# Expert weights in 16 KB runs and five places, with the guest projection's results kept in memory

### What does this kernel compute?

```python
# first block, mixture: top 4 of 32 experts for each token
logits = h @ router_w + router_b
for e in experts:                        # 8 MB + 4 MB of weights each
    u = h[of e] @ w_mlp1[e] + b_mlp1[e]  # 2048 columns
    glu, lin = min(u[::2], 7), clip(u[1::2], -7, 7)
    y = (glu * sigmoid(1.702 * glu) * (lin + 1)) @ w_mlp2[e] + b_mlp2[e]
    x = x + gate_of_mod * weight[e] * y
# second block, first layer
p  = modulate(x, sh1, sc1)   @ w_in      # needs the first block
pc = modulate(ctx, sh1c, sc1c) @ w_in    # does not: this is the "guest projection"
```

### What does the change do?

A piece is now 2 MB: 16 KB contiguous in memory for each partition, four rows of a w_mlp2 matrix or two pieces' worth of w_mlp1. Two steps share two pieces. The loop has five places of 16 KB per partition in place of eight of 8 KB, and a sixth piece is loaded ahead of the loop into room that the guest projection takes over later. SyncE issues the loads for freed places after every second step. ScalarE copies the guest results to two small buffers; SyncE stores them to memory, and the second block loads them. The refill behind the loop waits for the last step; before, it waited for the step two before that one. The counters start without the lead of 6, and the counted loop runs from 0.

```diff
-MOE_PLACES, MOE_EXTRA, LEAD = 8, 4, 6
+MOE_PLACES, MOE_FIRST, MOE_PIECES = 5, 6, 12
...
+        self.dram["kept_tok"] = nc.dram_tensor("kept_tok", (P, 2, TOKW), F32, kind="Internal").ap()
+        self.dram["kept_feat"] = nc.dram_tensor("kept_feat", (P, 5, S), F32, kind="Internal").ap()
...
-                for j in range(2):
-                    self.moe_load(sp, j, j % 2, 0)
+                self.moe_load(sp, 0, 0, 0)
...
             self.moe_more += [self.sb("moe_ring", [P, 2, KC * CW], ctx=moe) for _ in range(2)]
-            self.norm_out_project(lambda sp: [self.moe_load(sp, j, j % 2, 0) for j in range(2, 6)])
+            self.norm_out_project(lambda sp: [self.moe_load(sp, j, j % 2, 0) for j in (1, 2)])
...
+            self.guest_room = self.sb("guest_room", [P, 2, KC * CW], ctx=ctx)
+            self.guest_out = self.sb("guest_out", [P, 2, 2, SPAN], ctx=ctx)
+            self.guest_kept = self.counter("guest_kept")
             self.first_place = self.sb("moe_first_place", [P, 2, 2], ctx=ctx)
-            self.rms_modulate("norm2_g", 3, 4, lambda sp: [self.moe_load(sp, j, j % 2, 0) for j in (6, 7)])
+            self.rms_modulate("norm2_g", 3, 4, lambda sp: self.moe_load(sp, 3, 1, 0))
...
+                x = turn - 5
+                if x in taken_at:
+                    kind, i, *_ = plan[x]
+                    sp.wait_ge(taken.sem, taken.at(taken_at[x]))
+                    src = out[:, nth[x] % 2, :, :]
+                    if kind == "tok":
+                        dst = self.dram["kept_tok"][:, :, SPAN * i:SPAN * i + SPAN]
+                    else:
+                        src, dst = src[0:plan[x][4], 0, 0:S], self.dram["kept_feat"][0:plan[x][4], i, :]
+                    sp.dma_start(dst, src).then_inc(kept.sem, 16)
...
+                    if nth[x] >= 2:
+                        act.wait_ge(kept.sem, 16 * (nth[x] - 1))
                     for t, b in enumerate(outs(x)):
                         if kind == "tok":
-                            op = nc.scalar.copy(tok_c[:, t, SPAN * i:SPAN * i + SPAN], self.bank[b][:, :])
+                            op = nc.scalar.copy(out[:, nth[x] % 2, t, :], self.bank[b][:, :])
                         else:
-                            op = nc.scalar.copy(feat[i], self.bank[b][0:plan[x][4], 0:S])
+                            op = nc.scalar.copy(out[0:plan[x][4], nth[x] % 2, 0, 0:S], self.bank[b][0:plan[x][4], 0:S])
...
     def moe_spot(self, i, j):
 
-        if isinstance(i, int) and i == 0 and j < MOE_PLACES:
-            return (j if j < MOE_PLACES // 2 else MOE_PLACES // 2 + j), 16
-        return (j + 4) % MOE_PLACES, i * 48 + 16 * ((j + 4) // MOE_PLACES)
+        if not isinstance(i, int):
+            place = (MOE_PLACES - 1, 0, 1, 2)[j % 4]
+            before = len([g for g in range(MOE_PIECES * ROUNDS) if self.moe_spot(g // MOE_PIECES, g % MOE_PIECES)[0] == place])
+            return place, (i - ROUNDS) * 48 + 16 * (before + j // 4 + 1)
+        g = MOE_PIECES * i + j
+        if g < MOE_FIRST:
+            return (0, 1, 2, MOE_PLACES, 3, 4)[g], 16
+        return (g - MOE_FIRST) % MOE_PLACES, 16 * ((g - MOE_FIRST) // MOE_PLACES + 2)
+
+    def moe_next(self, g):
+
+        return {0: 6, 1: 7, 2: 8, 3: None, 4: 9, 5: 10}.get(g, g + MOE_PLACES)
 
     def moe_place(self, x):
 
-        own, shared = MOE_PLACES // 2, MOE_PLACES
-        if x < own:
-            return self.moe_more[x // 2][:, x % 2, :]
-        if x < shared:
-            return self.ring[:, x - own, :, :].rearrange("p a b -> p (a b)")
-        return self.moe_more[2][:, x - shared, :] if x < shared + 2 else self.tokens[0][:, x - shared - 2, :]
+        if x < 3:
+            return self.moe_more[x][:, :, :].rearrange("p a b -> p (a b)")
+        if x < MOE_PLACES:
+            return self.ring[:, 2 * x - 6:2 * x - 4, :, :].rearrange("p a b c -> p (a b c)")
+        return self.guest_room[:, :, :].rearrange("p a b -> p (a b)")
 
     def moe_load(self, sp, j, expert, i):
 
         own, place = bass.ds(expert, 1), self.moe_spot(i, j)[0]
-        if j < 2 * KC:
-            w = self.dram["w_mlp1"][0].rearrange("e (c p r) n -> e c r p n", p=P, r=2)[own, j // 4, j // 2 % 2, :, :]
+        if j < KC:
+            w = self.dram["w_mlp1"][0].rearrange("e (c p r) n -> e c p (r n)", p=P, r=2)[own, j // 2, :, :]
         else:
-            w = self.dram["w_mlp2"][0].rearrange("e (c p r s) n -> e c r p (s n)", p=P, r=2, s=2)[own, (j - 16) // 4, j // 2 % 2, :, :]
+            w = self.dram["w_mlp2"][0].rearrange("e (c p r) n -> e c p (r n)", p=P, r=4)[own, (j - KC) // 2, :, :]
         sp.dma_start(self.moe_place(place), w.rearrange("e p n -> (e p) n")).then_inc(self.moe_landed[place], 16)
...
-            for j in range(MOE_PLACES, MOE_PLACES + SLOTS):
-                counter, value = self.free_at[self.n_moe - SLOTS + j - MOE_PLACES]
-                sp.wait_ge(counter.sem, value)
+            for j in (4, 5):
+                for half in range(2):
+                    counter, value = self.free_at[self.n_moe - SLOTS + 2 * (j - 4) + half]
+                    sp.wait_ge(counter.sem, value)
                 self.moe_load(sp, j, j % 2, 0)
...
                 def up(i, tiles, kk):
 
-                    step_landed(i, kk)
+                    if kk % 2 == 0:
+                        step_landed(i, kk // 2)
                     for o in range(4):
                         for c, n_cols, m in tiles:
                             mm = nc.tensor.matmul(u_bank[o][c:c + n_cols, :], x[:, kk, c:c + n_cols],
-                                                  piece(i, 2 * kk + m)[:, 512 * o:512 * o + 512],
+                                                  piece(i, kk // 2 * 2 + m)[:, 2 * D * (kk % 2) + 512 * o:2 * D * (kk % 2) + 512 * o + 512],
                                                   start=False, stop=(kk == ups - 1), skip_group_check=True)
                     mm.then_inc(halves_done.sem, 1)
 
                 def down(i, tiles, part):
 
-                    step_landed(i, ups + part)
+                    if part % 2 == 0:
+                        step_landed(i, (ups + part) // 2)
                     for r in range(2):
                         for o in range(2):
                             for c, n_cols, m in tiles:
-                                at = D * r + 512 * o
+                                at = D * (2 * (part % 2) + r) + 512 * o
                                 mm = nc.tensor.matmul(y_bank[o][c:c + n_cols, :], hid[:, 2 * part + r, c:c + n_cols],
-                                                      piece(i, 2 * (ups + part) + m)[:, at:at + 512],
+                                                      piece(i, KC + part // 2 * 2 + m)[:, at:at + 512],
                                                       start=(part == 0 and r == 0), stop=(part == 3 and r == 1),
...
             def _(sp):
-                def load_step(i, step, experts_of):
-
-                    sp.wait_ge(halves_done.sem, i * steps + (LEAD + step - 3))
-                    for j in (2 * step, 2 * step + 1):
-                        self.moe_load(sp, j, experts_of[j % 2], i)
-
-                def first_step(step):
-
-                    sp.wait_ge(halves_done.sem, LEAD + step - 5)
-                    for j in (2 * step, 2 * step + 1):
-                        self.moe_load(sp, j, j % 2, 0)
-
                 def rounds():
                     own = {0: range(FIXED)}
-                    for i in range(ROUNDS):
-                        for turn in range(TURNS):
-                            if turn in STEP_TURNS:
-                                nth = i * steps + STEP_TURNS.index(turn)
-                                if nth < 2:
-                                    first_step(nth + 6)
-                                at, step = (nth + 4) // steps, (nth + 4) % steps
-                                if nth >= 4 and at < ROUNDS:
-                                    if at not in own:
-                                        if at == FIXED // 2:
-                                            sp.wait_ge(self.items_ready.sem, self.items_ready.at(1))
-                                        own[at] = [expert_of(sp, at * 2 + m) for m in range(2)]
-                                    load_step(at, step, own[at])
-                            yield
+                    for nth in range(ROUNDS * TURNS):
+                        if nth % TURNS in STEP_TURNS:
+                            done = nth // TURNS * steps + STEP_TURNS.index(nth % TURNS) + 1
+                            if done % 2 == 0:
+                                sp.wait_ge(halves_done.sem, done)
+                                for g in (self.moe_next(done - 2), self.moe_next(done - 1)):
+                                    if g and g < MOE_PIECES * ROUNDS:
+                                        at, j = g // MOE_PIECES, g % MOE_PIECES
+                                        if at not in own:
+                                            if at == FIXED // 2:
```

(121 more changed lines are left out.)

### What did one profiled run look like?

How to read it: one execution, slowest core, us unless ns; L and a number is a source line. 1 busy time by engine, 2 the same in 40 slices (tenths; PEclk the granted TensorE clock), 3 DMA queues, 4 the chain that set the end, 5 groups by cost and what they waited for, 6 DMA issues and landing times. The chain is left out here.

```text
span 2391.3 us, 32696 instructions
## 1 busy us (share of the span) xinstructions
PE 2260.6 (95%) x13332; PEld 1425.4 (60%) x13332; DVE 961.1 (40%) x1734; ACT 661.7 (28%) x1062; POOL 117.1 (5%) x136
## 2 busy tenths in 40 slices
PE   7999999999999999999989988999999999989998
PEld 4866443334344444444447554678888878458997
DVE  3455322221122122221236665644344454656664
ACT  3343211110111111111034554342121253454333
POOL 0200000000000000000000041200000100111001
PEclk9999999999999999999999999999999999999999
DMA  9577799999999999999995444232332324445652
GB/s 347 159 290 271 293 414 417 420 419 420 415 413 412 420 418 419 419 419 418 420 359 190 141 142 151 78 89 79 106 106 78 107 79 146 156 145 142 177 180 84
DMA packets 238644, 619.29 MB, mean 259 GB/s; under 512 B 13696, under 2 KB 165248, under 8 KB 180000
## 3 DMA queue, kind: packets, MB, share of 16 engines
q1 hardware_dynamic: 238496, 617.21, 68.6%
HBM read 614.01 MB, written 1.05 MB: 257 GB/s over the span
## 5 line engine op out<-in xcount | busy, mean ns | idle before, releaser
L2219 PE MATMUL banks<-moe_ring,moe_x 128*64 128x512 f32 (+1 forms) x1296 | 233.7, 595 | 12.8 <-DMA moe_ring<-in_w_mlp 12.8
L2859 PE MATMUL banks<-ff_xhi,ff_whi 128*128 128x512 f32 (+1 forms) x704 | 238.7, 339 | 7.1 <-DVE ff_xlo L2755 6.4
L2859 PE MATMUL banks<-ff_xhi,ff_wlo 128*128 128x512 f32 (+1 forms) x704 | 237.6, 338 | 0.0
L2859 PE MATMUL banks<-ff_xlo,ff_whi 128*128 128x512 f32 (+1 forms) x704 | 237.5, 337 | 0.0
L2219 PE MATMUL banks<-ring,moe_x 128*64 128x512 f32 (+1 forms) x1248 | 219.8, 595 | 0.2 <-DMA ring<-in_w_mlp 0.2
L548 DVE TENSOR_TENSOR ff_wlo<-ring,ff_whi 128x2048 fp32r<-128x2048 f32 (+2 forms) x72 | 152.1, 2112 | 97.3 <-ACT ff_whi L539 94.9
L2463 DVE SCALAR_TENSOR_TENSOR res<-banks,mod,res 128x256 f32<-128x256 f32 x136 | 59.6, 480 | 276.8 <-PE banks L2240 266.6
L2219 PEld LDWEIGHTS banks<-moe_ring,moe_x 128*64 128x64 f32 (+1 forms) x1296 | 71.7, 126 | 156.9 <-issue 155.7
L539 ACT CAST ff_whi<-ring 128x2048 fp32r<-128x2048 f32 (+2 forms) x72 | 126.8, 1761 | 124.8 <-PE banks L2891 118.3
L2219 PEld LDWEIGHTS banks<-ring,moe_x 128*64 128x64 f32 (+1 forms) x1248 | 66.8, 126 | 142.3 <-issue 142.2
L2859 PEld LDWEIGHTS banks<-ff_xhi,ff_whi 128*128 128x128 f32 x704 | 134.3, 191 | 24.0 <-DVE ff_xlo L2755 6.2
(11 more groups left out here) (479 smaller groups left out, 3750.1 us busy)
## 6 DMA issues: line engine op xcount, KB each, us to landing
moe_ring<-in_w_mlp SPq DMA_DIRECT2D x194, 1024.0 KB, 12.6
ring<-in_w_mlp SPq DMA_DIRECT2D x188, 1024.0 KB, 11.3
ring<-in_w_ada SPq DMA_DIRECT2D x64, 1024.0 KB, 5.0
ring<-in_w_ffn_in SPq DMA_DIRECT2D x88, 512.0 KB, 5.1
ring<-in_w_in SPq DMA_DIRECT2D x60, 512.0 KB, 4.9
ring<-in_w_out SPq DMA_DIRECT2D x24, 512.0 KB, 4.6
ring<-in_w_ffn_out SPq DMA_DIRECT2D x32, 384.0 KB, 3.2
front<-in_w_ada SPq DMA_DIRECT2D x8, 1024.0 KB, 15.3
```

The costliest lines, as they stand in the source:

```text
L2219: mm = nc.tensor.matmul(u_bank[o][c:c + n_cols, :], x[:, kk, c:c + n_cols], piece(i, 2 * kk + m)[:, 512 * o:512 * o + 512], start=False, s ...
L2859: mm = nc.tensor.matmul(bank[:, 0:width], w[:, k, :], xp[:, k, :], start=(k == 0 and term == 0), stop=(k == KC - 1 and term == 2))
```

### How long did it take before?

| | |
|---|---|
| median of 3 | 2391.82 us (2386.54 to 2393.46) |
| profiled execution | 2393.04 us, span 2391.3 us |
| TensorE matmuls busy | 2260.6 us (95%) |
| VectorE / ScalarE busy | 961.1 / 661.7 us |
| DMA | 619.29 MB in 238644 packets, mean 259 GB/s |
| loads of expert weights | 382 in the two rings of places, 1024 KB each |
| their median time from issue to landing | 12.6 us (moe_ring), 11.3 us (ring) |
| granted clock, mean | 0.986 |

### What was predicted before the run?

The prediction took the expert loop's DMA engines as saturated and TensorE as almost full, with matmuls setting the pace beyond about 13 us of gain. Sum: 2391.8 - 9 + 2 + 0.5, about 2385 us, range 2374 to 2399 us.

### What happened to the run time?

The edit cost 1.4% of the run time.

The changed kernel took 2424.52 us (median; 2424.0 to 2425.68) against 2391.04 us: a ratio of 1.0143, interval 1.0125 to 1.016, so 33.5 us slower. The profiled execution has a span of 2422.3 us against 2391.3 us.

What follows compares the result with a forecast made beforehand.

Steps and rivals of the forecast that it cites:

- Faster transfers give back 9 of at most 13 us: Expert loop: 16 KB runs assumed to bring 1 to 2% more bandwidth; 9 us credited of about 13 us waiting for weights.
- The coarser handover costs nothing in the sum: Expert loop: the sum 2391.8 - 9 + 2 + 0.5 us held no term for landing and releasing by pairs of steps.
- The refill for the second block comes 7 us later and costs 2 us: Behind the loop: ring refill waits for the last step, 7 us later; cost 1 to 3 us, taken as 2.
- Stores and loads of the guest results cost 0 to 1 us: Guest results' stores and loads go beside other work in a DMA share under 1; 0 to 1 us.
- The change leaves the wait for the copy of moe_y alone: Expert loop: TensorE's 17.7 us of waiting for the copy of moe_y stay as they are.
- It ends slower if the coarser places cost more, 1 us in each of 16 pairs, about 2410 us: Expert loop: TensorE waits 1 us more per pair, no bandwidth gained, late refill added: about 2410 us; slower by over 0.3%: 0.18.

### Why was the prediction wrong?

**What made the kernel slower.** TensorE waited for expert weights: 44 us in the changed kernel's loop, 13 us before, and for about 16 us after such waits it worked at the lower of its two granted clock levels. The new places are handed over in lumps of two steps, and the handover stops altogether before the last pair. Three costs make up the 34.9 us by which the loop grew (926.6 to 961.5 us in the profiled executions, from the copy of y that ends the first pair to the one that ends the last). First, at the end of the unrolled pairs SyncE still waits for the end of the fifteenth pair although it has nothing left to request there, and the counted loop uses only four of the five places: the DMA engines stood idle for 13 us and TensorE then waited 11.7 us. With the last pair unrolled like the rest and all five places kept, the loop was 14.7 us shorter (the median 11.7 us); which share is the wait's and which the fifth place's is open. Second, two steps share 4 MB: TensorE waits until all of it is down and gives none back before both steps are done. With 8 KB runs, waiting and releasing by single steps in the same 80 KB per partition made the loop 16.0 us shorter (ratio 1.0085 to 1.0018). Third, 4.9 us of the loop remain. The stores of the guest results, added to the kernel before with two more turns of its guest projection, cost 7.1 us of its loop (ratio 1.0017), and in the changed kernel two pairs in which a store of 512 KB falls are 4.9 and 7.1 us longer than before; with single steps the waits for the guest results' two small buffers were 3.7 us of the remainder. How the 4.9 us divide between stores and buffers is open. The sum is 14.7 + 16.0 + 4.9 us, less the 0.7 us that the 16 KB runs gained; each term is the difference of two profiled executions in a row of changes, so that it closes is no proof of the single terms.

**Faster transfers give back 9 of at most 13 us: failed.** The bound of 13 us is what TensorE waited for weights before, and the packets did become faster: 611 ns for 16 KB against 312 ns for 8 KB, 2%, where 1 to 2% was assumed. But nothing came of it: from 600 to 1000 us the windows showed 413 GB/s where before they showed 417. Exchanging the 16 KB runs for 8 KB runs, with the last pair unrolled and all else kept, changed the loop by 0.7 us and left the 413 GB/s as they were; giving places back and waiting by single steps changed it by 16.0 us. In this arrangement the handover of places set the pace, not the packets. The step credited a rate and did not ask whether the rate could be used.

**The coarser handover costs nothing in the sum: failed.** The sum had the terms -9, +2 and +0.5 us and none for waiting and releasing by pairs of steps, nor for the passage into the counted loop. The first measured 16.0 us, the second 14.7 us. These two terms, with the 9 us that did not come, are the miss.

The Trainium skill, page DMA: Bandwidth & Descriptors, section Bandwidth, puts the ceiling of the 16 ports through which the DMA engines reach SBUF at about 435 GB/s. The 414 to 420 GB/s of the loop before are over 95% of that, so by this figure hardly 5% was left to win by any length of run (an estimate). The same section names a lower limit of about 358 GB/s on the side of HBM; the rates measured here lie above it, so it did not bind in this kernel. The same page of the Trainium skill, section Rules for kernel authors, asks for 128 partitions and at least 1 MiB per DMA. Loads of 1 MB and of 2 MB both satisfy that, and both moved 413 GB/s.

**The refill for the second block comes 7 us later and costs 2 us: too high.** It did move. Here are its ten issues in the changed kernel, with the last pair's copies and the first split of the next stage:

```profile
1266.89 6.32 SPq L435 DMA_DIRECT2D ring<-in_w_in  x10
1266.90 1.07 ACT L2403 COPY moe_y<-banks 128x512 f32<-128x512 f32 x2 [11.43 <-PE banks L2251]
...
1273.70 1.90 ACT L542 CAST pr_whi<-ring 128x2048 fp32r<-128x2048 f32 x1 [4.43 <-PEq L252]
```

From the last pair's copy to that split it takes 6.8 us; before, it took 6.6 us. The put-back work fills that time anyway, and the first chunk had landed (at 1269.8 us) when the stage began at 1273.7 us.

**Stores and loads of the guest results cost 0 to 1 us: too low.** The reason given, a DMA share under 1, is true of the second block's loads and not of the stores: they go into the one queue that the loop keeps full, where the prediction itself had read a share of 1.01 to 1.02. Added to the kernel before they cost 2 to 7 us by the ratio's interval. What the second block's loads cost is too small to be told here: the part behind the loop was 1.8 us shorter than before.

**The change leaves the wait for the copy of moe_y alone: not so.** It fell from 17.7 to 12.9 us; why is open. The loss would have been larger without this.

**It ends slower if the coarser places cost more, 1 us in each of 16 pairs, about 2410 us: this was the right mechanism, with a chance of only 0.18.** The 16.0 us measured for pairwise waits and releases match that 1 us per pair in sum. That the figure fits so well is partly luck: it was a guess, and pair by pair the difference ran from -2.4 to +3.6 us. What made the difference between 2410 and 2424 us is the end of the loop, which the forecast did not see (14.7 us). It stands in the diff: `sp.wait_ge(halves_done.sem, done)` comes ahead of the test whether anything is left to load, and the counted loop's place is `(MOE_PLACES - 1, 0, 1, 2)[j % 4]`, four places of five.

**Why the mechanism got so small a chance.** The arithmetic of places looks harmless: 8 places of 1 MB less 2 in use, or 5 of 2 MB less 2 in use, are 6 MB ahead in either case. But what must be compared is the time from one release to the next with what is under way in it. A release now comes only after the gather, the transposes and two down steps, from 1044.6 to 1060.5 us: 16 us. In that time 420 GB/s bring 6.7 MB, and the queue runs dry whenever less than that is under way at its start; of this, 4 MB have just been requested. Before, the longest such stretch ended one down step, about 4 us, earlier, so that some 5 MB were enough (both are estimates from these times and this rate). The trace bears it out: ahead of the last pair the busy share of the DMA engines fell below 0.6 eleven times, and with releases after single steps it did not fall so low at all until the loop's last weights were in. And a step now starts only with 4 MB down instead of 2. With 8 KB runs, refining only the wait gave 11.7 us of the loop, refining only the release gave 8.9 us, so both halves count and their shares overlap. The idle moments of the DMA engines are a sign of late requests and not themselves the price: with 8 KB runs in place of 16 KB runs, still by pairs of steps, they fell from eleven (14.3 us in all) to six (6.1 us), and the loop was no shorter.

### What carries over to other kernels?

When places are made larger, compare the longest time between two releases with the bytes that are under way when it starts; the number of bytes held ahead says nothing by itself. Longer runs brought nothing measurable here, while the coarser handover that made room for them cost 16 us; where matmuls and transfers are nearly balanced, price the handover first. Count with a longer wait of TensorE also the clock that it can cost: here 3.5 us of waiting were followed by 6 us at half pace. When a software pipeline passes from unrolled rounds into a counted loop, follow the issuing engine through the seam: a wait with nothing behind it, or one place fewer, can drain the queue; here the DMA engines stood idle for 13 us and the last pair took 17.4 us longer.

### What did the runs show of the hardware?

A wait of a few microseconds cost more than itself. In the changed kernel TensorE waited from 1031.1 to 1034.6 us for weights, and its clock then was at the lower of its two levels (1.2 of 2.4 GHz) for about 6 us:

```profile
1031.00:1034.50 3.50, 0.10 (x2) 0.00 (x0) 2.15 (x10) 0.00 (x0) 0.00 (x0) 0.89 1.01 431
1034.50:1041.00 6.50, 6.42 (x16) 2.11 (x18) 0.29 (x1) 0.62 (x1) 0.00 (x0) 0.53 0.99 416
1041.00:1045.00 4.00, 4.00 (x20) 1.49 (x17) 0.73 (x2) 0.00 (x0) 0.00 (x0) 1.00 1.03 438
```

The columns are those of the windows view; PEclk, the third from the right, reads 0.89, 0.53, 1.00. A pair of matmuls followed the next every 0.85 us there instead of every 0.43 us. The interval between copies that holds this stretch took 69.0 us, where its neighbours took 62.4 and 60.3. After the wait of 11.7 us the same happened: from 1204.5 to 1209 us the granted clock was 0.63. How much of the 34.9 us is clock was not measured apart: the runs that shortened the waits also had fewer such places, three, two and one in their loops. An estimate can be read from the trace. The changed kernel's loop has four, each beginning during or within 1.1 us of the end of a wait of 2.6 to 11.7 us for weights, and the loop of the kernel before has none. TensorE worked for some 16 us in them at half its pace, so about 8 of the 34.9 us are lost there.
